# Opening a two-model fp32 kernel by halves of the channels, with x loaded ahead of w_ada

**Profile.** How to read it: one execution, slowest core, us unless ns; L and a number is a source line. 1 busy time by engine, 2 the same in 40 slices (tenths; PEclk the granted TensorE clock), 3 DMA queues, 4 the chain that set the end, 5 groups by cost and what they waited for, 6 DMA issues and landing times.

```text
span 1741.4 us, 24621 instructions
## 1 busy us (share of the span) xinstructions
PE 1671.8 (96%) x10100; PEld 1413.2 (81%) x10100; DVE 1210.3 (70%) x1372; ACT 932.9 (54%) x1052; POOL 241.0 (14%) x216
## 2 busy tenths in 40 slices
PE   4999998999899998999989999999999999999999
PEld 2887876888689896788867899878888899978887
DVE  2547668899975857989986585566667655657664
ACT  4435545877544644688756463554436655445342
POOL 0420020000034001001016402000001710210000
PEclk8999998999999998999999999999999999999999
DMA  9975586999855245799938345556655634536552
GB/s 381 331 278 194 215 313 251 379 375 377 308 178 170 98 146 222 291 384 374 339 110 278 124 143 170 178 171 209 216 169 195 204 123 144 191 123 218 193 193 73
DMA packets 172479, 393.11 MB, mean 226 GB/s; under 512 B 6128, under 2 KB 110576, under 8 KB 150352
## 3 DMA queue, kind: packets, MB, share of 16 engines
q1 hardware_dynamic: 169952, 381.71, 61.9%
q0 software_dynamic: 1712, 7.50, 1.2%
q10 hardware_dynamic: 704, 2.33, 0.3%
HBM read 390.46 MB, written 1.05 MB: 225 GB/s over the span
## 4 chain that ended last, share of the span: by engine, by line
PE 76%; DVE 7%; POOL 6%; issue 5%; ACT 4%; DMA 1%; POOLq 0%; ACTq 0%; DVEq 0%
PE ps L585 18%; PE ps L587 18%; PE ps L586 18%; PE ps L645 6%; PE ps L646 3%; DVE low L2014 2%; PE ps L718 2%; ACT whi L1409 2%; POOL TB L2959 1%; PE ps L920 1%; PE ps L888 1%; PE ps L903 1%; PE ps L649 1%; DMA xs<-in_x 1%; PE ps L603 1%
## 5 line engine op out<-in xcount | busy, mean ns | idle before, releaser
L2014 DVE TENSOR_TENSOR low<-raw,whi 128x2048 fp32r<-128x2048 f32 x310 | 711.0, 2303 | 288.0 <-ACT whi L1409 286.3
L1409 ACT ACTIVATE whi<-raw 128x2048 fp32r<-128x2048 f32 x310 | 590.7, 1913 | 284.4 <-PE ps L587 215.9
L585 PE MATMUL ps<-HH,whi 128*128 128x256 f32 x960 | 275.6, 287 | 0.0
L586 PE MATMUL ps<-HH,whi 128*128 128x256 f32 x960 | 271.5, 283 | 0.0
L587 PE MATMUL ps<-HH,low 128*128 128x256 f32 x960 | 271.5, 283 | 0.0
L585 PE MATMUL ps<-whi,HH 128*128 128x512 f32 (+1 forms) x640 | 247.6, 387 | 17.4 <-DVE low L2014 7.2
L587 PE MATMUL ps<-whi,HH 128*128 128x512 f32 (+1 forms) x640 | 243.1, 380 | 0.0
L586 PE MATMUL ps<-low,HH 128*128 128x512 f32 (+1 forms) x640 | 243.1, 380 | 0.0
L585 PEld LDWEIGHTS ps<-HH,whi 128*128 128x128 f32 x960 | 183.9, 192 | 13.6 <-issue 13.2
L586 PEld LDWEIGHTS ps<-HH,whi 128*128 128x128 f32 x960 | 184.0, 192 | 0.0
L587 PEld LDWEIGHTS ps<-HH,low 128*128 128x128 f32 x960 | 183.9, 192 | 0.0
(11 more groups left out here) (351 smaller groups left out, 2530.2 us busy)
## 6 DMA issues: line engine op xcount, KB each, us to landing
raw<-in_w_gu SPq DMA_DIRECT2D x80, 1024.0 KB, 5.2
raw<-in_w_ff SPq DMA_DIRECT2D x66, 1024.0 KB, 5.0
raw<-in_w_in SPq DMA_DIRECT2D x58, 1024.0 KB, 5.4
raw<-in_w_d SPq DMA_DIRECT2D x40, 1024.0 KB, 5.4
raw<-in_w_gate SPq DMA_DIRECT2D x32, 1024.0 KB, 5.4
ada<-in_w_ada_s SPq DMA_DIRECT2D x16, 1024.0 KB, 7.2
raw<-in_w_out SPq DMA_DIRECT2D x16, 1024.0 KB, 5.1
AR<-in_w_ada_s SPq DMA_DIRECT2D x13, 1024.0 KB, 8.8
```

The lines of the kernel that those rows point to most:

```text
L585: pe.matmul(out, lhs[0], rhs[0], start=start, stop=False)
L586: pe.matmul(out, lhs[0], rhs[1], start=False, stop=False)
L1409: act.activation(wide(i, whi), wide(i, raw), ACT.Copy).then_inc(*up("w_hi", i))
L2014: dve.tensor_tensor(wide(i, low), wide(i, raw), wide(i, whi).bitcast(F32), ALU.subtract).then_inc(*up("w_lo", i))
```

**Timings so far.**

| | us |
|---|---|
| median of 3 runs | 1745.12 |
| lowest and highest | 1743.94, 1749.65 |
| the profiled execution's own time | 1743.22 |
| its span in the trace | 1741.4 |

**Reference program.**

```python
cond = jax.nn.silu(c)
for l in range(DEPTH):
    mod = cond @ w_ada[l] + b_ada[l]                      # 1024 x 6144
    sh1, sc1, g1, sh2, sc2, g2 = jnp.split(mod, 6, -1)
    h = _layer_norm(x) * (1.0 + sc1) + sh1
    mix = _mixer(h, w_in[l], ...)                         # first of all:
    # proj = h @ w_in;  qa, ka, va, qd, kd, vd, gates = split(proj)
    # widths 512, 128, 128, 768, 768, 768, 2048
    ...
```

**Change tried.** x is the first transfer of SyncE, ahead of w_ada; cols goes ahead of cons on ScalarE's queue. The projections `ka`, `va` and the first part of `vd` become one pair of 512-wide half units (`kv`), by a new order of the columns of w_in in memory, in both layers. In layer 0 the first three pairs are laid out by channel halves: TensorE does steps 0 to 3 and the first half of H, then the first halves of `qa`, `kv` and `vd12`, with steps 4 to 7 and the second half's transposes between these pieces, then the second halves. The pieces accumulate in six PSUM banks. The first layer norm takes its factors from VectorE's bn_stats, as later norms do, in place of two ScalarE passes. Step 6 lands in Bf[0] and not in T2.

`mod_out` and `mod_fin`, `mod_step`, `mod_sums`, `hi`, `lo`, `ln`, `ln_factors`, `row_pair` and `part` existed before and are unchanged.

```diff
@@ -168,14 +168,12 @@
     out = {}
     for l in range(L):
         w = dr["w_in"][l]
-        for a in range(2):
-            out["A", l, "qa", a] = unit4(w, a, 0)
-        out["A", l, "ka"] = unit8(w, 512)
-        out["A", l, "vd", 0] = unit8(w, 2304)
-        for a in range(2):
-            out["A", l, "vd12", a] = unit4(w, a, 2304 + S)
+        first = [("qa", 0), ("kv", 512), ("vd12", 1024 + 6 * S)]
+        for name, c0, a in ([(n, c, a) for a in range(2) for n, c in first] if l == 0 else
+                            [(n, c, a) for n, c in first for a in range(2)]):
+            out["A", l, name, a] = unit4(w, a, c0)
         for i in range(6):
-            out["A", l, "qk", i] = unit8(w, 768 + S * i)
+            out["A", l, "qk", i] = unit8(w, 1024 + S * i)
         for i in GATE_ORDER:
             out["A", l, "gate", i] = unit8(w, 3072 + S * i)
         out["A", l, "pb"] = unit2(dr["w_pb"][l])
@@ -399,7 +397,7 @@
 
 
         G0, G1, AR0, AR1 = G[:, 0:2048], G[:, 2048:4096], AR[:, 0:2048], AR[:, 2048:4096]
-        mod_slot = [TB, G0, G1, AR0, AR1, AR[:, 4096:6144], T2, ada, TB, G0, G1, AR0]
+        mod_slot = [TB, G0, G1, AR0, AR1, AR[:, 4096:6144], Bf[0], ada, TB, G0, G1, AR0]
         mod_slot += [ada, G0, G1, ada, G0, G1, ada, G0, ada, G0, ada] + [AR0, ada] * 3 + [AR0, AR1, ada, Bf[0], Bf[1], ada, Bf[0]]
         mod_slot += [ada, AR0, AR1, AR[:, 4096:6144], ada, AR0, ada, G0, ada, Bf[0], Bf[1], ada]
@@ -497,13 +495,20 @@
                     sp.dma_start(wide(i, raw), w[expert(name[1], name[3])].rearrange("o p c -> p (o c)")
                                  ).then_inc(*up(f"raw{i % NRAW}", i, by=16))
 
-            for s in range(8):
+            sp.dma_start(x[:, :, :], dr["x"].rearrange("(t p) d -> p t d", p=P)).then_inc(*up("x_in", by=16))
+            for s in range(4):
                 load_mod(sp, s)
-            load(4)
-            for s in range(8, 12):
+            load(3)
+            for s in range(4, 8):
                 load_mod(sp, s)
+            load(6)
+            load_mod(sp, 8)
+            load_mod(sp, 9)
             load(7)
-            for name, s in ((("qa", 1), 12), (("ka",), 13), (("vd", 0), 14), *((("qk", i), 15 + i) for i in range(5)),
+            load_mod(sp, 10)
+            load(8)
+            load_mod(sp, 11)
+            for name, s in ((("vd12", 0), 12), (("qa", 1), 13), (("kv", 1), 14), *((("qk", i), 15 + i) for i in range(5)),
                             *((("gate", GATE_ORDER[g]), s) for g, s in ((0, 20), (1, 21), (2, 22)))):
                 load(number["A", 0, *name] + 7)
                 load_mod(sp, s)
@@ -814,29 +819,83 @@
                     for c in range(2):
                         leave(("acc", kind, l, t, c), ("res", kind, l, "ff", t, c))
 
-            def first_block(l):
+            def opening():
+                sid = "A", 0, 1
+
+                def turn(t, kq):
+                    b = bank(pe, "lift", sid, t, kq)
+                    pe.wait_ge(*at("a_norm", *sid, t))
+                    for j in range(4):
+                        k = 4 * kq + j
+                        ins = pe.transpose(b[:, j * P:(j + 1) * P], xn[:, t, k * P:(k + 1) * P], ident)
+                    ins.then_inc(*up("mm", "lift", sid, t, kq))
+
+                def turned(t, kq):
+                    leave(("lift", sid, t, kq), ("lift_a" if t else "lift_d", sid, t, kq))
+
+                def piece(name, us, a, t):
+                    if t == 0:
+                        us.append(unit("A", 0, name, a))
+                    b = ps(name, 0, t) if a else bank(pe, name, 0, t)
+                    H_ready(sid, t, a)
+                    part(us[a], a, t, b).then_inc(*up("mm", name, 0, t, a))
+                    if t:
+                        spent[us[a][0]] = name, 0, 1, a
+
+                for s in range(3):
+                    mod_step(s)
+                pe.wait_ge(*at("cons_in"))
+                for t in range(2):
+                    turn(t, 0)
+                for t in range(2):
+                    turned(t, 0)
+                mod_step(3)
+                mod_sums(0)
+                q, kv, v = [], [], []
+                for t in range(2):
+                    piece("qa", q, 0, t)
+                mod_step(4)
+                mod_step(5)
+                piece("kv", kv, 0, 0)
+                mod_step(6)
+                mod_step(7)
+                turn(0, 1)
+                piece("kv", kv, 0, 1)
+                mod_sums(1)
+                piece("vd12", v, 0, 0)
+                turn(1, 1)
+                for t in range(2):
+                    turned(t, 1)
+                piece("vd12", v, 0, 1)
+                for t in range(2):
+                    piece("qa", q, 1, t)
+                for t in range(2):
+                    leave(("qa", 0, t), ("qa", 0, t))
+                mod_turn(0, "qa")
+                for t in range(2):
+                    piece("kv", kv, 1, t)
+                for t in range(2):
+                    leave(("kv", 0, t), ("va", 0, t), ("pj_a", "vd", 0, 0, t))
+                mod_turn(0, "vd1")
+                for t in range(2):
+                    piece("vd12", v, 1, t)
+                for t in range(2):
+                    leave(("vd12", 0, t), ("pj_a" if t else "pj_d", "vd12", 0, t))
+                mod_turn(0, "vd2")
+
+            def first_products(l):
                 sid = "A", l, 1
-                if l:
-                    lift(sid, xn, 0, "a_norm", *sid, 0)
-                    mod_turn(l, "in")
-                us = [unit("A", l, *x) for x in (("qa", 0), ("qa", 1), ("ka",), ("vd", 0))]
-                b = bank(pe, "qa", l, 0)
-                bk, bv = bank(pe, "ka", l), bank(pe, "vd", l, 0)
-                for t in range(2):
-                    if t:
-                        b = bank(pe, "qa", l, 1)
-                    for a in range(2):
-                        H_ready(sid, t, a)
-                        part(us[a], a, t, b).then_inc(*up("mm", "qa", l, t, a))
-                        spent[us[a][0]] = "qa", l, 1, a
-                    row_tile(us[2], ("ka", l), bk, t)
-                    if l and t == 0:
-                        lift(sid, xn, 1, "a_norm", *sid, 1)
-                    row_tile(us[3], ("vd", l, 0), bv, t)
+                lift(sid, xn, 0, "a_norm", *sid, 0)
+                mod_turn(l, "in")
+                us, kv = pair_units("A", l, "qa"), pair_units("A", l, "kv")
+                for t in range(2):
+                    row_pair(us, ("qa", l), bank(pe, "qa", l, t), t, sid)
+                    row_pair(kv, ("kv", l), bank(pe, "kv", l, t), t, None,
+                             (lambda: None) if t else lambda: lift(sid, xn, 1, "a_norm", *sid, 1))
                 for t in range(2):
                     leave(("qa", l, t), ("qa", l, t))
-                leave(("ka", l), ("va", l))
-                leave(("vd", l, 0), ("pj_a", "vd", l, 0))
+                for t in range(2):
+                    leave(("kv", l, t), ("va", l, t), ("pj_a", "vd", l, 0, t))
                 mod_turn(l, "qa")
                 us = pair_units("A", l, "vd12")
                 bs = [bank(pe, "vd12", l, t) for t in range(2)]
...
@@ -1383,15 +1446,7 @@
 
             pe.wait_ge(*at("p_const"))
             pe.wait_ge(*at("csil"))
-            for s in range(4):
-                mod_step(s)
-            mod_sums(0)
-            pe.wait_ge(*at("cons_in"))
-            lift(("A", 0, 1), xn, 0, "a_norm", "A", 0, 1, 0)
-            for s in range(4, 8):
-                mod_step(s)
-            mod_sums(1)
-            lift(("A", 0, 1), xn, 1, "a_norm", "A", 0, 1, 1)
+            opening()
             for l in range(L):
                 first_block(l)
             for l in range(L):
...
@@ -1658,15 +1703,46 @@
                 if l:
                     mem_lift(0, (1,))
 
+            def opening():
+                sid = "A", 0, 1
+                scale, bias, out = modc(0, 1), modc(0, 0), turned_rows(sid)
+
+                def lift_1(kq):
+                    act.wait_ge(*at("mm", "lift", sid, 1, kq))
+                    act.wait_ge(*at("mod_cols", kq))
+                    for j in range(4):
+                        k = 4 * kq + j
+                        ins = act.activation(out[:, k, P:2 * P], ps("lift", sid, 1, kq)[:, j * P:(j + 1) * P], ACT.Identity,
+                                             scale=scale[:, k:k + 1], bias=bias[:, k:k + 1])
+                    ins.then_inc(*up("lift_a", sid, 1, kq))
+
+                def H_hi(t, kq):
+                    act.wait_ge(*at("lift_a" if t else "lift_d", sid, t, kq))
+                    v = (slice(None), slice(4 * kq, 4 * kq + 4), slice(t * P, (t + 1) * P))
+                    act.activation(H[0][v], out[v], ACT.Copy).then_inc(*up("H_hi", sid, t, kq))
+
+                ln(sid, 0)
+                ln(sid, 1)
+                mod_out(0)
+                hi(0)
+                H_hi(0, 0)
+                lift_1(0)
+                H_hi(1, 0)
+                hi(1)
```

(105 more changed lines are left out.)

**Outcome.** The edit saved 0.63% of the run time.

The changed kernel takes 1733.78 us (1729.84 to 1735.46, 6 runs) against 1744.53 us (1740.77 to 1749.65, 6 runs): ratio 0.9937, 95% interval 0.9924 to 0.9951, so 10.75 us less, and 8.5 to 13.3 by the interval. The prediction was 1738.6 with a range from 1734.5; it was taken from the 1745.12 of three earlier executions, and 0.6 us of the miss is that base. The profiled execution after took 1735.46 us, its span is 1733.6 us; before they were 1743.22 and 1741.4.

What follows compares the result with a forecast made beforehand. The opening was taken as bound by a chain to TensorE's first product, not by the weight stream: 12.4 us earlier less 6.2 owed gives 6.2, with better order about 6.5, so 1738.6 us, range 1734.5 to 1743.5.

Steps and rivals of the forecast that it cites:

- The start: Layer 0 opening: TensorE's first product starts at about 26.3 us, 12.4 us earlier than before.
- The first column sums: Opening chain, after mod_row at 19.5 us: the sums of steps 0 to 3 take 1.87 us, ending at 21.4.
- The owed work: After the first product: TensorE still owes steps 4 to 7 (4.2 us), second sums and eight transposes; 6.2 us in all.
- the same within 0.5: Opening products: the twelve pieces and the 256-wide products they replace cost the same within half a microsecond.
- TensorE waits for nothing: After the first product: no named wait for the next hundred microseconds; weights do not take the gain back.
- The rival: Half units wait for splits or H's second half, TensorE pauses at half clock: 1746 us; no separate chance, slower 0.06.
- the start at half clock: First products: 0.63 us matmuls until 43 us, paid in both kernels, so no difference.
- the later stages: Everything behind the opening: shifts as a whole, with no further gain or loss counted.

**Why the prediction was wrong.**

The main cause of the measured gain is the earlier first product in layer 0: 25.96 us in place of 38.67, 12.7 us earlier, of which TensorE gives back 6.0, mostly for the steps 4 to 7 of w_ada with their sums and transposes, which it now does later. What is left stands in the traces as 6.7 us at the first transposes of qa, behind all the projections (114.4 against 121.1); a second trace of each kernel has 5.2 (115.0 against 120.2). Both parts of the change are needed for that start. With x moved back behind the two small inputs of ScalarE's queue the first product started at 34.25 and the kernel took 1742.91 us; with x first and nothing else changed it started at 35.17 and the kernel took 1741.47; with both it was 1733.78 and, again, 1735.31. What the timed executions gained beyond the 6.7 us (4.1 us the first time, 1.4 the second) goes with a higher mean granted clock.

- **The start was right, partly by luck.** Forecast 26.3, measured 25.96 and 26.38. Two links missed and cancel. The first column sums ran at full clock (1.05 us, forecast 1.87 from the kernel before). The transposes of the first halves of both tiles, which the forecast left out of the chain, took 1.71 us on it, so step 3 started at 18.32 and not 17.74; with x first and nothing else it started at 17.39, so about half of the transposes was in the way.
- **The owed work was nearly right.** Forecast 6.2 us for steps 4 to 7, the second sums and eight transposes. Taken at full clock (the time less half of what ran at half clock), the way from the first product to the transposes of qa is 80.1 us in both traces before, 85.5 in three with the new opening and 79.5 with steps 4 to 7 done ahead of the products. So 6.0 us are owed, and the new units save 0.6, where the forecast had the same within 0.5.
- **TensorE waits for nothing, as forecast.** After 25.96 no wait of TensorE stands in the trace until 140 us. The rival, that crowded ScalarE and VectorE hold up the pieces, did not come. With the old units in layer 1 the kernel took 1734.07 us beside 1735.31, so nothing of the gain comes from there.
- **The step that failed** is the clock, which the sum put at nothing: the forecast had the start at half clock (1.2 GHz) as paid alike in both kernels and the later stages as shifted as a whole, and so turned 6.5 us of one trace into 6.5 us of the median. The median fell by 10.75 us the first time and by 8.1 the second. The opening before has two stretches at half clock (22.9 to 29.7 and 36.5 to 43.3 us), the new one has one (21.5 to 31.7). Of these, 4.7 us lay in the products before and 5.7 after (3.9 and 6.1 in the second traces); that took back 0.5 and 1.1 us. Behind the opening the clock differs as well. The mean over all executions is 0.9806 before and 0.9840 after, and at 0.9 us for each 0.001 that goes with 3.1 of the 9.6 us between the means. About 0.9 of these 3.1 is the opening's own, so the estimate for the change alone is 6.5 to 7.4 us, beside 6.5 forecast.
- **The two measurements also differ in clock.** The changed kernel had a mean of 1733.33 us at 0.9850 the first time and 1735.20 at 0.9828 the second; 0.9 us for each 0.001 makes 2.0 us, and 1.9 lie between them. In the second, where the clock of both kernels is on record, the means are 8.6 us apart, 1.9 of them with the clock.
- **Why the clock is higher after** is shown only for the opening. For the rest it is open: the stretches at half clock near 270, 470 and 690 us are in every trace, but their length changes between executions of the same program, and the means of five or ten executions still differ between kernels (0.9796 with only x first, 0.9860 with steps 4 to 7 first). No run here holds the clock fixed.
- **The range was too narrow** for that: its lower end, 1734.5, was missed by 0.7 us, with single executions of the changed kernel from 1729.84 to 1736.19 and of the kernel before from 1739.31 to 1749.65. Of these 0.7 us, 0.6 is the base: the three executions before the forecast had a median of 1745.12, the six beside the result 1744.53.

**What to carry to other kernels.**

In an opening, write down when each input lands and which engine in program order stands behind it; here a 1 MB input issued third on a second queue landed at 17.5 us and held ScalarE, the sums and the lift, and first in the main queue it was there at 6.8. Moving it alone brought the first product 3.5 us forward. Products that start on the part of the data that is there early, with the new layer norm, brought it another 9.2 forward, and most of that was paid again: the gain is the earlier start less what is still owed, not the earlier start. For changes below 1% compare the mean granted clock of the executions along with their times: 0.003 of it went with 3 us here.

**What the runs showed of the hardware.**

The same program is granted different clocks from execution to execution: from 0.978 to 0.987 in the mean for the kernel before, with 1747.56 us at 0.978 and 1739.31 at 0.986. The stretch at half clock at the start of the products ended at 31.7, 32.5 and 29.7 us in three executions with the same opening, each time while TensorE ran without a wait. The Trainium skill, TensorE: Matmul & The Clock Gate, "Part 1: The HAM clock gate (the "warmup" mystery)", says that the number of slow matmuls at the start varies between runs of one kernel; the three traces agree. It advises against fitting to one count.

In the first trace of the kernel before, the clock also fell (0.57 in the mean from 234 to 238 us), while TensorE was busy without a wait. It had done 16 small broadcasts (2.05 us from 231.35) and a step just ahead; the second trace has the same row (2.05 us from 230.45) and kept the full clock.
